# A hybrid decoder layer on eight cores: new order of the constant loads, and VectorE's SBUF operations in softmax sums, norms and output scaling put elsewhere

## The chip, the cores and the metric

The kernel runs as one launch on the 8 cores of one Trainium2 chip. Each core has five engines with queues of their own: TensorE (PE in the profile, with its weight loads as PEld), VectorE (DVE), ScalarE (ACT), GpSimd (POOL) and SyncE (SP). They read and write SBUF (128 partitions) and, all but GpSimd in this kernel, the eight PSUM banks; SP and GpSimd issue the DMA transfers. The cores do the same work on different data and don't talk to each other. The metric is the device time of the slowest core in microseconds.

## What is computed

One decoder layer on x of shape (16, 2048, 1024), in float32. `mod` are six vectors from c (shift, scale and gate for either half of the layer); every norm is an RMS norm over 1024 channels.

```python
mod = c_act @ ada_w[l] + ada_b[l]
sh1, sc1, g1, sh2, sc2, g2 = [m[:, None, :] for m in jnp.split(mod, N_MOD, axis=-1)]
u = rms_norm(h, norm_mix_pre[l]) * (1.0 + sc1) + sh1
y = hybrid_mixer(u, ...)
h = h + g1 * rms_norm(y, norm_mix_post[l])
u = rms_norm(h, norm_ffn_pre[l]) * (1.0 + sc2) + sh2
y = conv_ffn(u, ...)
h = h + g2 * rms_norm(y, norm_ffn_post[l])
```

The mixer projects u once (4872 columns) and feeds two branches. The first is windowed attention (window 128, 8 query heads, 2 key heads) with a learned sink per head in the softmax:

```python
m = jnp.maximum(jnp.max(scores, axis=-1, keepdims=True), sink)
p = jnp.exp(scores - m)
probs = p / (jnp.sum(p, axis=-1, keepdims=True) + jnp.exp(sink - m))
```

The second is a gated delta rule (4 heads of 128, chunks of 64): a short causal convolution and L2 norms of q and k, a triangular solve per chunk, a state that is carried from chunk to chunk, and `rms_norm(o, norm_w) * silu(z)` at the end. Both branches are projected, gated by sigmoids, added, and projected again. `conv_ffn` is an up-projection to 2 x 2816 columns, a causal convolution of width 3, GELU times value, and a down-projection.

## The kernel before

Each core takes two of the 16 sequences, each in four tiles of 512 tokens: eight tiles, numbered t = 0 to 7, each of four blocks b of 128 tokens. The residual x of a tile stays in SBUF (`xh`, float32). A tile passes through the mixer and then through the FFN, and while tile t is in its FFN, tile t+1 is in its mixer, so two tiles are in flight at any time.

The order of each engine is written out by hand. A step is a name with indices: `at.b.i` (attention), `dn.b.phase` (delta rule), `es.b` and `den.b` (the sink's part of the softmax sum), `xA`/`xB`/`xT` (square, scaling and transposes of the norm ahead of the mixer), `pnA`/`pnB`/`pnT` (the same ahead of the FFN), `pw.b`/`p2.b` (squares for the two norms behind mixer and FFN), `y` (scaling by that norm's factor), `dw` (down-projection), `ma`, `md`, `up` and so on. `PLACES_OF` gives each step of each engine a due time within a period, `HEAD_OF` has exceptions for single tiles, and the steps are sorted by their times. `_add_setup` does it for the start of tile 0. Nothing is reordered while the kernel runs: an engine stops at a semaphore and whatever stands behind waits too.

Steps that the change touches, with lines of the kernel before:

- **Setup.** SP issues, in this order, `cst` (256 KB), `vec` (130.5 KB), `rowb` and `cact` (8 KB each), `lm_st` (the causal mask, 448 KB), `raug`, `selsb` (49.5 KB) and two blocks of x (512 KB each) into the two buffers `xnb` (L2100 on). At the same time GpSimd issues the first four loads of the modulation weights (1 MB each; L1871) and the first four units of the projection weights. VectorE's first step casts the masks (L1539). PE then makes the modulation vectors in four groups (L910), VectorE adds them up (L1526, `mod`; L1534, `wc`), and with them the first transposed blocks of x are scaled out of PSUM into `uT`. Blocks 2 and 3 of tile 0 go through the same two buffers, so their loads wait for the transposes of blocks 0 and 1.
- **Norm ahead of mixer and FFN.** ScalarE squares a block with a sum, VectorE adds epsilon, GpSimd raises to the power -0.5 (L1937, L1941), and then the block of 1024 columns is scaled in place: even blocks by ScalarE (L1264, L1294), odd ones by VectorE (`xB`, L1569; `pnB`, L1597). PE transposes.
- **Softmax sum.** After the row maxima of a block VectorE subtracts `nsink` (es, L1687, 8 columns), ScalarE takes the exponential, VectorE adds it to the sum (den, L1708) and takes the reciprocal (L1710).
- **Norm of the delta rule's output.** VectorE sums squares, multiplies by 1/128 and adds `eqc` (L1782), GpSimd takes the power, VectorE multiplies.
- **Behind the FFN.** The first 512 columns of the down-projection are copied from PSUM to `y2s` by VectorE (`dw`, L1844), as their bank is needed. ScalarE squares `y2s` and the second half in PSUM (L1467). VectorE scales both halves by the norm's factor and by `g2w` (L1822 from SBUF, L1823 from PSUM) into one of two buffers `yt`; GpSimd adds it to `xh` in two operations of 512 columns (`po`, L2035), and SP stores the block.

## Time and profile before

| | |
|---|---|
| median of three runs | 2567.74 us (2567.69 to 2568.27) |
| the profiled execution | 2581.3 us |
| its span on core 2, the slowest | 2579.8 us |
| spans of the eight cores | 2538.7 to 2579.8 us |
| PE busy on core 2 | 2242.0 us, 87% |
| VectorE | 1624.8 us, 63% |
| ScalarE | 1435.0 us, 56% |
| GpSimd | 1280.3 us, 50% |
| DMA | 351.26 MB, mean 136 GB/s |

The times that count are those of the runs without a profile; the profiled execution is one more run, and its own time is the one to hold its rows against. Times of the rows are in us from the start of core 2's span, means of an operation in ns. The PE clock is given as the share of full speed that was granted. The chain is followed back from the last instruction to what released each step, so its shares say what the end of the span hung on; busy shares say only how much of an engine is taken.

### The profile page before, as it was taken

The numbers are of one execution on the slowest core, as the hardware profiler recorded it, in microseconds if no ns is written. First come the engines' busy times: TensorE is split into PE (matmuls) and PEld (weight loads), VectorE is DVE, ScalarE is ACT, GpSimd is POOL, SyncE is SP. The second block draws the span as 40 slices with busy tenths as digits, with TensorE's granted clock in tenths as the row PEclk, the third lists the DMA queues.
The fourth block names the chain that finished last, engine by engine and source line by source line (L and its number), as shares of the span: only waits on it lengthen the run. The fifth ranks groups of instructions, "written<-read, shape, count | busy, mean of one in ns | idle before, by whom it ended". The sixth has DMA issues, their size and how long they took to land.

```text
span 2579.8 us, 47811 instructions; the slowest of 8 cores (2538.7 to 2579.8 us)
## 1 busy us (share of the span) xinstructions
PE 2242.0 (87%) x13905; PEld 1205.9 (47%) x14138; DVE 1624.8 (63%) x3198; ACT 1435.0 (56%) x3216; POOL 1280.3 (50%) x1309
## 2 busy tenths in 40 slices
PE   2666887898879998999989998999899998997796
PEld 1334534454344554555455554555455544553342
DVE  1565557756487567865687557856687568853451
ACT  1443456744378445764578446755577447842461
POOL 0243245653476626663476436653576436663452
PEclk9877997999989998999989998999989998998787
DMA  9833573577947966475523442334523442334232
GB/s 176 167 56 67 117 140 72 93 140 195 214 94 166 207 200 171 124 196 164 176 100 127 143 167 97 140 110 154 187 83 119 153 168 93 115 114 161 94 112 76
DMA packets 60440, 351.26 MB, mean 136 GB/s; under 512 B 6899, under 2 KB 8092, under 8 KB 33308
## 3 DMA queue, kind: packets, MB, share of 16 engines
q1 hardware_dynamic: 46652, 257.69, 29.0%
q0 software_dynamic: 13536, 90.49, 20.9%
q8 instruction: 123, 2.02, 0.3%
q14 instruction: 129, 1.06, 0.1%
HBM read 390.39 MB, written 48.26 MB: 170 GB/s over the span
## 4 chain that ended last, share of the span: by engine, by line
PE 65%; DVE 13%; issue 9%; ACT 5%; DMA 4%; POOL 3%; DVEq 1%; ACTq 0%; SPq 0%; POOLq 0%
PE ps L963 31%; PE ps L1221 11%; PE ps L1198 3%; PE ps L1171 2%; PE ps L1185 2%; DVE ps L1680 2%; DVE rA L1676 2%; PE ps L1008 2%; DVE rA L1641 2%; DMA wr<-wts 1%; PE ps L953 1%; PE ps L1106 1%; PE ps L945 1%; PE ps L1120 1%; DMA rN<-selc 1%
## 5 line engine op out<-in xcount | busy, mean ns | idle before, releaser
L963 PE MATMUL ps<-uT,wr 128*128 128x512 bf16 x4785 | 1130.7, 385 | 36.3 <-DVE rA L1641 6.2
L963 PEld LDWEIGHTS ps<-uT,wr 128*128 128x128 bf16 x4928 | 472.6, 99 | 567.4 <-issue 108.5
L1221 PE MATMUL ps<-wr,rH 128*128 128x512 bf16 x1357 | 325.5, 386 | 3.7 <-DMA wr<-wts 0.5
L2050 POOL TENSOR_TENSOR rF<-rF 128x511 f32<-128x511 f32 x176 | 222.9, 1269 | 147.5 <-DVE rF L1840 123.4
L2042 POOL TENSOR_TENSOR rH<-rF 128x512 bf16<-128x512 f32 x176 | 223.5, 1271 | 128.4 <-ACT rF L1493 119.9
L1641 DVE SCALAR_TENSOR_TENSOR rA<-ps,vec,rA 128x509 f32<-128x509 f32 (+2 forms) x288 | 211.8, 746 | 68.2 <-ACT hdn L1340 48.1
L1221 PEld LDWEIGHTS ps<-wr,rH 128*128 128x128 bf16 x1408 | 135.7, 99 | 146.7 <-issue 29.5
L2035 POOL TENSOR_TENSOR xh<-xh,rH 128x512 f32<-128x512 f32 x128 | 166.1, 1318 | 35.1 <-DVE rH L1819 32.6
L1762 DVE TENSOR_TENSOR rN<-ps,mk 128x512 bf16<-128x512 f32 x192 | 130.0, 684 | 72.0 <-PE ps L1106 71.5
L1479 ACT ACTIVATE rF<-ps,vec 128x510 f32<-128x510 f32 x176 | 121.6, 691 | 78.0 <-POOL rH L2042 41.8
L1831 DVE SCALAR_TENSOR_TENSOR rF<-ps,vec,rF 128x510 f32<-128x510 f32 x176 | 130.9, 744 | 48.6 <-ACT hff L1480 48.1
L1838 DVE SCALAR_TENSOR_TENSOR rF<-ps,vec,rF 128x510 f32<-128x510 f32 x176 | 130.8, 743 | 46.1 <-ACT rF L1488 45.9
L1418 ACT ACTIVATE rN<-ps 128x512 bf16<-128x512 f32 x160 | 93.6, 601 | 112.3 <-PE ps L1116 112.3
L2022 POOL TENSOR_TENSOR rH<-rH 128x512 bf16<-128x512 f32 x64 | 73.8, 1154 | 163.5 <-DVE rH L1798 157.8
L1484 ACT ACTIVATE rF<-ps,vec 128x510 f32<-128x510 f32 x176 | 121.4, 690 | 52.0 <-PE ps L963 51.1
L1835 DVE SCALAR_TENSOR_TENSOR rF<-ps,vec,rF 128x511 f32<-128x511 f32 x176 | 131.9, 749 | 18.4
L1372 ACT ACTIVATE rA<-rA,nm 128x256 bf16<-128x256 f32 (+1 forms) x256 | 125.9, 497 | 25.3 <-DVE nm L1682 21.9
L1198 PE MATMUL ps<-wr,rH 128*128 128x512 bf16 x496 | 126.2, 409 | 12.5 <-POOL rH L2022 3.3
L2012 POOL TENSOR_TENSOR rN<-rN,half 128x4 f32<-128x4 f32 x32 | 32.8, 1025 | 197.4 <-DVE rN L1782 197.3
L1488 ACT ACTIVATE rF<-ps,vec 128x511 f32<-128x511 f32 x176 | 123.0, 699 | 6.9 <-POOL rF L2050 6.9
L1339 ACT ACTIVATE rA<-ps,vec 128x509 f32<-128x509 f32 x96 | 65.8, 686 | 106.1 <-PE ps L963 106.0
L2027 POOL TENSOR_TENSOR por<-por,half 128x1 f32<-128x1 f32 x64 | 36.8, 575 | 154.3 <-DVE por L1809 93.5
(219 smaller groups left out, 4158.9 us busy)
## 6 DMA issues: line engine op xcount, KB each, us to landing
wr<-wsc_up SPq DMA_DIRECT2D x61, 1024.0 KB, 5.1
wr<-wts POOLq DMA_DIRECT2D x54, 1024.0 KB, 13.2
wr<-wsc_dn SPq DMA_DIRECT2D x22, 1024.0 KB, 4.9
wr<-wts POOLq DMA_DIRECT2D x25, 768.0 KB, 10.7
wr<-wsc_ma SPq DMA_DIRECT2D x22, 768.0 KB, 5.2
wr<-wsc_md SPq DMA_DIRECT2D x22, 768.0 KB, 4.7
xnb<-x SPq DMA_DIRECT2D x32, 512.0 KB, 7.0
xh<-x SPq DMA_DIRECT2D x32, 512.0 KB, 6.6
```

What stands on the lines that cost most here:

```text
L963: i = mm(out=p, lhsT=wu[:, kc, c0:c0 + 128], rhs=uT[t % 2][:, kc, :], start=kc == 0, stop=kc == KC - 1)
L1198: i = mm(out=p[:, 512 * hf:512 * hf + 512], lhsT=m1[:, kc, blk(b)], rhs=wo_[:, kc, :], start=kc == 0, stop=kc == KC - 1)
L1221: i = mm(out=p, lhsT=hidT[:, fc, blk(b)], rhs=wd[:, f, :], start=fc == 0, stop=fc == NPAIR - 1)
L1372: i = fn(out=P[:, h, 0:nk], in_=sc[i_ % 2][:, e, 0:nk], func=AF.Exp, bias=nm[g % 2][:, h:h + 1], accum_out=den[g % 2][:, h:h + 1])
L1641: stt(out=acc[:, c % 2, sh:T], in0=p[:, 0:T - sh], scalar=vc(V_DNC, jt * 12 + c), in1=acc[:, c % 2, sh:T], op0=ALU.mult, op1=ALU.add).then ...
L1762: tt(out=S["Z"], in0=pb(f"y{l}"), in1=mk[:, l, :].unsqueeze(1).to_broadcast([128, 4, 128]), op=ALU.mult).then_inc(*VD.up(f"z{l}"))
L1831: stt(out=acc[:, 0, 2:T], in0=p[:, 0:T - 2], scalar=vc(V_FFC, pr), in1=acc[:, 0, 2:T], op0=ALU.mult, op1=ALU.add).then_inc(*V_up.up("g0"))
L1835: stt(out=acc[:, 0, 1:T], in0=p[:, 0:T - 1], scalar=vc(V_FFC, 44 + pr), in1=acc[:, 0, 1:T], op0=ALU.mult, op1=ALU.add).then_inc(*V_up.up(" ...
L1838: stt(out=acc[:, 1, 2:T], in0=p[:, 0:T - 2], scalar=vc(V_FFC, NPAIR + pr), in1=acc[:, 1, 2:T], op0=ALU.mult, op1=ALU.add).then_inc(*V_up.u ...
L2035: i = tt(out=xh[:, b, c0:c0 + 512], in0=xh[:, b, c0:c0 + 512], in1=yt[n % 2][:, c0:c0 + 512], op=ALU.add)
L2042: tt(out=hidT[:, pr, :], in0=ffp[pr % 3][:, 0, :], in1=ffp[pr % 3][:, 1, :], op=ALU.mult).then_inc(*G_hid.up("h"))
L2050: tt(out=acc, in0=acc, in1=fft[pr % 2][:, 1:T], op=ALU.add).then_inc(*G_up.up("v"))
```

## The change

1. **Setup.** SP issues the constants from the small to the large, and GpSimd waits for all seven before it issues any load of weights. All four blocks of x of tile 0 are loaded at once, blocks 2 and 3 into a piece of `rA` that is free at that time (`xn0`), and their steps are placed together: four squares, four scalings, eight pairs of transposes. The loads of tile 0's residual x move behind tile 0's fourth z projection.
2. **Norm scalings.** `xB` and `pnB` of odd blocks go from VectorE to ScalarE; VectorE has neither any more.
3. **Softmax sum.** es and the addition of den go from VectorE to GpSimd; the reciprocal stays.
4. **Delta rule's norm.** With `eqc` scaled by 128 once a tile, GpSimd only adds it ahead of its power, and VectorE's multiplication takes in the factor of the root of 128.
5. **Behind the FFN.** VectorE's copy out of PSUM becomes a product with `g2w`; ScalarE's square of the first half reads PSUM; VectorE's scaling of it from SBUF becomes ScalarE's scaled copy (a new step `y.p2.b` there); GpSimd adds 1024 columns at once.
6. **Order.** The tables get the new steps, and `HEAD_OF` an entry for tile 7. On PE only the step `gw.1` of tile 1 moves.

One line of a table (ScalarE's exceptions for the tile after the first):

```diff
+1:dw.0=523.443 1:dw.1=526.827 1:dw.2=526.957 1:dw.3=527.824 1:p2.0=531.503 1:p2.1=531.809 1:y.p2.0=535.048 1:p2.2=547.512 1:y.p2.1=555.103 1:p2.3=555.689
```

The places of the setup and of the residual loads:

```diff
-                    at[n, 0, i] = first + 2 + (3 if i > 1 else 0) + (1 if n == "xB" else 0) + 0.1 * i
+                    at[n, 0, i] = first + 2 + (1 if n == "xB" else 0) + 0.1 * i
...
-                    at["xT", 0, hf, k] = first + 4 + 3 * hf + 0.1 * k
+                    at["xT", 0, hf, k] = first + 4 + 0.5 * hf + 0.1 * k
...
-        pool["xA", 0, i] = first + 2 + (3 if i > 1 else 0) + 0.1 * i
+        pool["xA", 0, i] = first + 2 + 0.1 * i
...
-            sp["xl", t, b] = po["po", "p2", t - 1, b] + 9.0 if t else -1e6 + 20
+            sp["xl", t, b] = po["po", "p2", t - 1, b] + 9.0 if t else AT["ACT"]["xA", 1, 1] - 11.9
```

SP's loads of x, residual and new:

```diff
             def xl(t, b):
                 if t:
                     w.wait_ge(d_o[b], 16 * t)
+                else:
+                    w.wait_ge(*P_z.at("z", 3))
                 sp.dma_start(out=xh[:, b, :], in_=xrow(x, t, b)).then_inc(d_x[b], 16)
...
-                n = 2 * t + b // 2
-                if n:
-                    w.wait_ge(*P_xt.at("t", 4 * n - 1))
-                sp.dma_start(out=xnb[b % 2][:, :], in_=xrow(x, t, b)).then_inc(d_xn[b % 2], 16)
+                if t:
+                    w.wait_ge(*P_xt.at("t", 8 * t + 4 * (b // 2) - 1))
+                sp.dma_start(out=xnbuf(t, b), in_=xrow(x, t, b)).then_inc((d_xn0 if t == 0 and b > 1 else d_xn)[b % 2], 16)
```

ScalarE:

```diff
             def xB(t, b):
-                if b % 2 == 0:
-                    w.wait_ge(*G_xr.at("r", 4 * t + b))
-                    fn(out=xnb[0][:, :], in_=xnb[0][:, :], func=AF.Copy, scale=pn_r[:, NB + b:NB + b + 1]).then_inc(*A_xb.up("x"))
+                w.wait_ge(*G_xr.at("r", 4 * t + b))
+                fn(out=xnbuf(t, b), in_=xnbuf(t, b), func=AF.Copy, scale=pn_r[:, NB + b:NB + b + 1]).then_inc(*A_xb.up("x"))
...
             def pnB(t, b):
-                if b % 2 == 0:
-                    w.wait_ge(*G_rs.at("r", 4 * t + b))
-                    if t:
-                        w.wait_ge(*V_po.at("y", PO_NO["p2", t - 1, NB - 1]))
-                    else:
-                        w.wait_ge(*P_ada.at("t1", 5))
-                    fn(out=xn[:, b, :], in_=xh[:, b, :], func=AF.Copy, scale=pn_r[:, b:b + 1]).then_inc(*A_xn.up(f"x{b}"))
+                w.wait_ge(*G_rs.at("r", 4 * t + b))
+                if t:
+                    w.wait_ge(*V_po.at("y", PO_NO["p2", t - 1, NB - 1]))
+                    w.wait_ge(*A_yp.at("y", t * NB - 1))
+                else:
+                    w.wait_ge(*P_ada.at("t1", 5))
...
-                w.wait_ge(*V_es.at("d", g))
+                w.wait_ge(*G_es.at("d", g))
                 fn(out=es[g % 2], in_=es[g % 2], func=AF.Exp).then_inc(*A_es.up("e"))
...
-                    src, total = ps[BANK["dw", t, 1, 0, b]] if hf else y2s[:, b, :], p2_ss[:, hf, b:b + 1]
+                    src, total = ps[BANK["dw", t, hf, 0, b]], p2_ss[:, hf, b:b + 1]
...
+            def post(kind, t, b):
+                n = PO_NO[kind, t, b]
+                w.wait_ge(*G_pr.at("r", n))
+                if n > 1:
+                    w.wait_ge(*G_po.at("x", n - 2))
+                w.wait_ge(*V_y0.at("c", t * NB + b))
+                fn(out=yt[n % 2][:, 0:512], in_=y2s[:, b, :], func=AF.Copy, scale=po_r[n % 2][:, 0:1]).then_inc(*A_yp.up("y"))
```

VectorE:

```diff
-            def xB(t, b):
-                if b % 2:
-                    w.wait_ge(*G_xr.at("r", 4 * t + b))
-                    ts(out=xnb[1][:, :], in0=xnb[1][:, :], scalar1=pn_r[:, NB + b:NB + b + 1], scalar2=None, op0=ALU.mult).then_inc(*V_xb.up("x"))
...
-            def pnB(t, b):
-                if b % 2:
-                    w.wait_ge(*G_rs.at("r", 4 * t + b))
-                    if t:
-                        w.wait_ge(*V_po.at("y", PO_NO["p2", t - 1, NB - 1]))
-                    else:
-                        w.wait_ge(*P_ada.at("t1", 5))
-                    ts(out=xn[:, b, :], in0=xh[:, b, :], scalar1=pn_r[:, b:b + 1], scalar2=None, op0=ALU.mult).then_inc(*V_xn.up(f"x{b}"))
...
-                    if i_ == 3:
-                        if g > 1:
-                            w.wait_ge(*V_av.at("d", g - 2))
-                        w.wait_ge(*V_sc.at("m", n))
-                        tt(out=es[g % 2], in0=nm[g % 2], in1=nsink, op=ALU.subtract).then_inc(*V_es.up("d"))
...
-                w.wait_ge(*A_es.at("e", g))
-                w.wait_ge(*A_ex.at("p", SC_NO["at", t, b, 3]))
-                tt(out=den[g % 2], in0=den[g % 2], in1=es[g % 2], op=ALU.add).then_inc(*V_av.up("d"))
-                w.wait_ge(*V_av.at("d", g))
+                w.wait_ge(*G_de.at("d", g))
                 dve.reciprocal(out=den[g % 2], in_=den[g % 2]).then_inc(*V_av.up("r"))
...
-                    w.wait_ge(*VD.at("ss", n))
-                    w.wait_ge(*V_eq.at("e", t))
-                    stt(out=S["ss"], in0=S["ss"], scalar=1.0 / 128.0, in1=eqc[:, b, :], op0=ALU.mult, op1=ALU.add).then_inc(*VD.up("t"))
                 elif ph == 21:
                     w.wait_ge(*GN.at("rs", n))
                     w.wait_ge(*PD.at("o", n))
-                    tt(out=S["F1"], in0=pb("o"), in1=col4(S["rs"]), op=ALU.mult).then_inc(*VD.up("y1"))
+                    stt(out=S["F1"], in0=pb("o"), scalar=128.0 ** 0.5, in1=col4(S["rs"]), op0=ALU.mult, op1=ALU.mult).then_inc(*VD.up("y1"))
...
-                    w.wait_ge(*V_y0.at("c", t * NB + b))
-                    stt(out=yt[n % 2][:, 0:512], in0=y2s[:, b, :], scalar=r[:, 0:1], in1=g2w[:, 0:512], op0=ALU.mult, op1=ALU.mult)
                     i = stt(out=yt[n % 2][:, 512:1024], in0=ps[BANK["dw", t, 1, 0, b]], scalar=r[:, 0:1], in1=g2w[:, 512:1024], op0=ALU.mult, op1=ALU.mult)
...
-                cp(out=y2s[:, b, :], in_=ps[BANK["dw", t, 0, 0, b]]).then_inc(*V_y0.up("c"))
+                w.wait_ge(*A_gw.at("w", 2 * (t // NT) + 1))
+                tt(out=y2s[:, b, :], in0=ps[BANK["dw", t, 0, 0, b]], in1=g2w[:, 0:512], op=ALU.mult).then_inc(*V_y0.up("c"))
```

GpSimd:

```diff
+            def es_(t, b):
+                g = t * NB + b
+                w.wait_ge(*V_sc.at("m", SC_NO["at", t, b, 3]))
+                if g > 1:
+                    w.wait_ge(*G_de.at("d", g - 2))
+                tt(out=es[g % 2], in0=nm[g % 2], in1=nsink, op=ALU.subtract).then_inc(*G_es.up("d"))
+
+            def den_(t, b):
+                g = t * NB + b
+                w.wait_ge(*A_es.at("e", g))
+                w.wait_ge(*A_ex.at("p", SC_NO["at", t, b, 3]))
+                tt(out=den[g % 2], in0=den[g % 2], in1=es[g % 2], op=ALU.add).then_inc(*G_de.up("d"))
...
-                    w.wait_ge(*VD.at("t", n))
+                    w.wait_ge(*VD.at("ss", n))
+                    w.wait_ge(*V_eq.at("e", t))
+                    tt(out=S["ss"], in0=S["ss"], in1=eqc[:, b, :], op=ALU.add).then_inc(*GN.up("t"))
+                    w.wait_ge(*GN.at("t", n))
...
-                for c0 in (0, 512):
-                    i = tt(out=xh[:, b, c0:c0 + 512], in0=xh[:, b, c0:c0 + 512], in1=yt[n % 2][:, c0:c0 + 512], op=ALU.add)
-                i.then_inc(*G_po.up("x"))
+                else:
+                    w.wait_ge(*A_yp.at("y", t * NB + b))
+                tt(out=xh[:, b, :], in0=xh[:, b, :], in1=yt[n % 2], op=ALU.add).then_inc(*G_po.up("x"))
...
             w.wait_ge(*G_set.at("c"))
+            w.wait_ge(d_vec, 64)
+            w.wait_ge(d_msk, 48)
             ada_load(0)
             ada_load(1)
```

SP's setup:

```diff
-            sp.dma_start(out=cst[:, :], in_=consts).then_inc(d_vec, 16)
-            sp.dma_start(out=vec[:, :], in_=vecs).then_inc(d_vec, 16)
+            sp.dma_start(out=cact[:, :], in_=cT).then_inc(d_vec, 16)
             sp.dma_start(out=rowb[:, :], in_=bass.AP(rowc.tensor, 0, [[0, 128], [1, 16]])).then_inc(d_vec, 16)
-            sp.dma_start(out=cact[:, :], in_=cT).then_inc(d_vec, 16)
-            sp.dma_start(out=lm_st, in_=lmask).then_inc(d_msk, 16)
             sp.dma_start(out=raug[0:32, :], in_=relb).then_inc(d_msk, 16)
             sp.dma_start(out=selsb[0:33, :], in_=selc).then_inc(d_msk, 16)
-            xn_(0, 0)
-            xn_(0, 1)
+            sp.dma_start(out=vec[:, :], in_=vecs).then_inc(d_vec, 16)
+            sp.dma_start(out=cst[:, :], in_=consts).then_inc(d_vec, 16)
+            sp.dma_start(out=lm_st, in_=lmask).then_inc(d_msk, 16)
+            for b in range(NB):
+                xn_(0, b)
             w.wait_ge(*V_set.at("esb"))
             sp.dma_start(out=escr, in_=Esb[0:8, :]).then_inc(d_esc, 16)
             w.wait_ge(d_esc, 16)
             sp.dma_start(out=Hk, in_=bass.AP(escr.tensor, 0, [[1, 128], [NX, 8], [1, 256]])).then_inc(d_hk, 16)
-            xn_(0, 2)
-            xn_(0, 3)
```

**ScalarE at the start of the program**, from its first squares of x on. `xnb` and `rA` are blocks of x, `jk` is a waste output, `uT` is the transposed input of the projections. Before:

```order
L1259 ACTIVATE jk,pnss<-xnb 128x1024 x2
L1264 ACTIVATE xnb<-xnb,pnr 128x1024
L1275 ACTIVATE uT<-ps,mod,wc 128x256 x4
L1259 ACTIVATE jk,pnss<-xnb 128x1024 x2
L1264 ACTIVATE xnb<-xnb,pnr 128x1024
L1275 ACTIVATE uT<-ps,mod,wc 128x256 x4
```

After:

```order
L1374 ACTIVATE jk,pnss<-xnb 128x1024 x2
L1374 ACTIVATE jk,pnss<-rA 128x1024 x2
L1378 ACTIVATE xnb<-xnb,pnr 128x1024 x2
L1378 ACTIVATE rA<-rA,pnr 128x1024 x2
L1389 ACTIVATE uT<-ps,mod,wc 128x256 x8
```

The second pair of squares and the second pair of scalings stand ahead of all eight evictions now, and ScalarE has all four scalings; before it had blocks 0 and 2.

**VectorE where tile 3's norms meet the next tile's attention.** `ssc` and `por` are sums for norms, `ps` a PSUM bank. Before:

```order
L1682 TENSOR_TENSOR nm<-ps,nsink 128x2
L1652 TENSOR_SCALAR ssc<-ps 128x4
L1693 COPY rA<-ps 128x512
L1588 TENSOR_SCALAR pnr<-pnss 128x1
L1597 TENSOR_SCALAR rF<-xh,pnr 128x1024
L1807 TENSOR_SCALAR por<-pwss 128x1
L1652 TENSOR_SCALAR ssc<-ps 128x4 x2
L1708 TENSOR_TENSOR den<-den,es 128x8
L1710 RECIPROCAL den<-den 128x8
L1725 COPY rN<-ps 128x4
L1819 SCALAR_TENSOR_TENSOR rH<-ps,por,g1w 128x1024
```

After:

```order
L1790 TENSOR_TENSOR nm<-ps,nsink 128x2
L1760 TENSOR_SCALAR ssc<-ps 128x4
L1796 COPY rA<-ps 128x512
L1705 TENSOR_SCALAR pnr<-pnss 128x1
L1906 TENSOR_SCALAR por<-pwss 128x1
L1760 TENSOR_SCALAR ssc<-ps 128x4 x2
L1810 RECIPROCAL den<-den 128x8
L1825 COPY rN<-ps 128x4
L1918 SCALAR_TENSOR_TENSOR rH<-ps,por,g1w 128x1024
```

The scaling of the last block (L1597) and den's addition (L1708) are gone from between the small steps; the reciprocal stands where it stood.

**GpSimd at the same place.** Before:

```order
L1941 TENSOR_TENSOR pnr<-pnr,half 128x1 x2
L1951 TENSOR_TENSOR rA<-dqk 128x512
L1941 TENSOR_TENSOR pnr<-pnr,half 128x1
L2027 TENSOR_TENSOR por<-por,half 128x1
L1958 TENSOR_TENSOR rinv<-ssc,half 128x16
L1959 TENSOR_TENSOR pcol<-ssc,half 128x16
L1962 TENSOR_TENSOR pcol<-pcol,bcol 128x16
```

After:

```order
L2039 TENSOR_TENSOR pnr<-pnr,half 128x1 x2
L2049 TENSOR_TENSOR rA<-dqk 128x512
L2067 TENSOR_TENSOR es<-nm,nsink 128x8
L2039 TENSOR_TENSOR pnr<-pnr,half 128x1
L2141 TENSOR_TENSOR por<-por,half 128x1
L2073 TENSOR_TENSOR den<-den,es 128x8
L2056 TENSOR_TENSOR rinv<-ssc,half 128x16
L2057 TENSOR_TENSOR pcol<-ssc,half 128x16
L2060 TENSOR_TENSOR pcol<-pcol,bcol 128x16
```

es stands behind a product of the delta rule, and den's addition behind the power `pr.pw.3`.

**ScalarE behind that FFN stage**, where y is scaled for the output. Before:

```order
L1424 ACTIVATE Sbf<-Sst 128x512
L1467 ACTIVATE jk,p2ss<-ps 128x512
L1259 ACTIVATE jk,pnss<-xnb 128x1024
L1467 ACTIVATE jk,p2ss<-ps 128x512
L1421 ACTIVATE rN<-ps 128x512
L1418 ACTIVATE rN<-ps 128x512
L1259 ACTIVATE jk,pnss<-xnb 128x1024
L1421 ACTIVATE rN<-ps 128x512
L1441 ACTIVATE rH<-ps 128x512
L1264 ACTIVATE xnb<-xnb,pnr 128x1024
```

After:

```order
L1538 ACTIVATE Sbf<-Sst 128x512
L1581 ACTIVATE jk,p2ss<-ps 128x512
L1589 ACTIVATE rH<-rF,por 128x512
L1374 ACTIVATE jk,pnss<-xnb 128x1024
L1581 ACTIVATE jk,p2ss<-ps 128x512
L1535 ACTIVATE rN<-ps 128x512
L1532 ACTIVATE rN<-ps 128x512
L1374 ACTIVATE jk,pnss<-xnb 128x1024
L1589 ACTIVATE rH<-rF,por 128x512
L1535 ACTIVATE rN<-ps 128x512
L1555 ACTIVATE rH<-ps 128x512
L1589 ACTIVATE rH<-rF,por 128x512
L1378 ACTIVATE xnb<-xnb,pnr 128x1024
```

A scaled copy stands between squares and copies of the delta rule (L1535, L1555), three of the four in these rows.

## Rows read from the trace of the kernel before

**Rows 1.** The cores: the slowest.
```profile
core 2: 2579.8 us, clock 0.925
```

**Rows 2.** Windows, core 2: stretch, busy us (instructions) by engine, clock, DMA share, GB/s.
```profile
0.00:50.00 50.00, 11.13 (x46) 3.73 (x46) 3.82 (x12) 5.29 (x8) 4.87 (x15) 1.00 0.95 172
1290.00:1320.00 30.00, 21.99 (x154) 15.12 (x153) 25.61 (x57) 20.64 (x56) 23.64 (x23) 0.73 0.23 89
2500.00:2550.00 50.00, 49.65 (x188) 20.68 (x190) 12.75 (x24) 13.02 (x31) 13.21 (x11) 0.81 0.23 82
```

**Rows 3.** The page: busy time, PE in tenths of 40 slices, chain by engine.
```profile
PE 2242.0 (87%) x13905; PEld 1205.9 (47%) x14138; DVE 1624.8 (63%) x3198; ACT 1435.0 (56%) x3216; POOL 1280.3 (50%) x1309
...
PE   2666887898879998999989998999899998997796
...
PE 65%; DVE 13%; issue 9%; ACT 5%; DMA 4%; POOL 3%; DVEq 1%; ACTq 0%; SPq 0%; POOLq 0%
```

**Rows 4.** The chain in the first 80 us: start us, us, what.
```profile
59.44 9.96 DMA xnb<-x
...
78.57 2.91 PE ps L963 x7
```

**Rows 5.** The timeline of the start: start us, us, engine, line, operation.
```profile
33.26 0.63 DVE L1539 CAST mk<-rN 128x896 bf16<-128x896 f32 x1 [33.26 <-DMA rN<-selc]
...
48.48 1.89 PE L910 MATMUL ps<-rH,cactb 128*2 128x512 bf16 x8
...
52.07 0.25 DVE L1534 SCALAR_TENSOR_TENSOR wc<-mod,vec 128x8 f32<-128x8 f32 x2
```

**Rows 6.** DMA issues of the first 40 us: KB each, us to landing.
```profile
vec<-vecs SPq DMA_DIRECT2D x1, 130.5 KB, 3.2
...
cact<-cT SPq DMA_DIRECT2D x1, 8.0 KB, 18.0
```

**Rows 7.** Line L1871, the loads of the modulation weights, first 90 us.
```profile
DMA to landing us min/median/max: 13.7/23.3/33.7
```

**Rows 8.** Queues, 0 to 40 us, then 60 to 75: packets, MB, share.
```profile
q0 software_dynamic: 742, 4.97, 76.2%
...
q1 hardware_dynamic: 1436, 3.72, 77.8%
```

**Rows 9.** VectorE's groups by form: count, busy us, mean ns, idle before.
```profile
L1822 DVE SCALAR_TENSOR_TENSOR rH<-rF,por,g2w 128x512 f32<-128x512 f32 x32 | 30.1, 941 | 10.5 <-POOL por L2027 9.8 <-issue 0.4
...
L1569 DVE TENSOR_SCALAR xnb<-xnb,pnr 128x1024 f32<-128x1024 f32 x16 | 18.9, 1182 | 3.7 <-POOL pnr L1937 3.7
L1597 DVE TENSOR_SCALAR rF<-xh,pnr 128x1024 f32<-128x1024 f32 x16 | 16.0, 999 | 0.9 <-POOL pnr L1941 0.8
L1687 DVE TENSOR_TENSOR es<-nm,nsink 128x8 f32<-128x8 f32 x32 | 15.4, 481 | 3.3
...
L1782 DVE SCALAR_TENSOR_TENSOR rN<-rN,eqc 128x4 f32<-128x4 f32 x32 | 11.3, 352 | 4.4 <-DVE rN L1779 1.8
```

**Rows 10.** Groups of ScalarE and GpSimd, in the same form.
```profile
L1467 ACT ACTIVATE jk<-rF 128x512 bf16<-128x512 f32 x32 | 20.0, 624 | 22.3 <-DVE rF L1844 21.4 <-ACT jk L1467 0.4
...
L2035 POOL TENSOR_TENSOR xh<-xh,rH 128x512 f32<-128x512 f32 x128 | 166.1, 1318 | 35.1 <-DVE rH L1819 32.6 <-DVE rH L1823 2.5
...
L1906 POOL TENSOR_TENSOR cdn<-hdn,vec 128x12 f32<-128x12 f32 x24 | 5.2, 217 | 0.4 <-POOL hdn L1890 0.4
```

**Rows 11.** The timeline in the norm stage of a middle tile.
```profile
1293.10 1.29 DVE L1687 TENSOR_TENSOR es<-nm,nsink 128x8 f32<-128x8 f32 x1
...
1315.65 1.51 DVE L1597 TENSOR_SCALAR rF<-xh,pnr 128x1024 f32<-128x1024 f32 x1
```

**Rows 12.** The chain at the end of the span.
```profile
2563.01 2.61 POOL xh L2035 x2
...
2565.88 0.54 POOL por L2027
2566.42 2.49 POOL xh L2035 x2
```

526 lines of the change are left out of this document (321 added, 205 removed).

## The prediction

> **What bounds the kernel now.** I read the cores first, then the page's shares and chain, then the chain and the timeline of the first 80 us, then the place where one tile's norms meet the next tile's attention, then the end. The slowest core is core 2, 2579.8 us [rows 1]; the run itself took 2581.3 us, and the median of the three runs is 2567.7 us, 13.6 us below. A likely place of the difference is the last stage, where core 2's granted clock is 0.81 while PE is busy all the time [rows 2]. What I take off below does not touch that stage's clock, so I work out a difference in us and take it from either time.
>
> TensorE is busy 87% and the chain lies on it for 65% [rows 3]. Its row of tenths reads 9 or 8 from the thirteenth of 40 slices nearly to the end, so there only a wait that PE itself makes is worth anything. Two places are different. At the start PE is busy for 11.1 of the first 50 us [rows 2]: the first projection starts at 78.57 behind a load of x of 9.96 us [rows 4], and the chain ahead of that waits for a DMA of constants until 33.26 [rows 5]. And where one tile's norms meet the next tile's attention (1290 to 1320 us), PE is busy for 22.0 of 30 us, VectorE for 25.6, GpSimd for 23.6, and the mean clock is 0.73 [rows 2].
>
> **Start: the small loads first.** Before, VectorE's first cast (the masks) waits until 33.26 us for lmask and selc [rows 5], and ScalarE's first operation waits for cT. These are small transfers. vecs (130.5 KB), issued ahead of the large casts' data, took 3.2 us; cT (8 KB), issued one us later, took 18.0 [rows 6]. So it is the eight large transfers of GpSimd's queue that hold them up, and the change makes GpSimd wait for all seven. I expect them down at 9 us (the last is issued at about 4.5 us, plus 3.2 us, plus room for the 448 KB; bounds 7 and 13). The same order has a price: the four modulation loads start 7 us later. Their end is what counts then. The fourth took 33.7 us from its issue at 3.7 [rows 7], so it landed near 37.4.
>
> The new end by rates: in the first 40 us GpSimd's queue moved 4.97 MB in 76.2% of 40 us of engine time, 163 GB/s of written bytes; from 60 to 75 us SP's queue moved 3.72 MB in 77.8% of 15 us, 319 GB/s [rows 8]. Four modulation loads are 4.19 MB, so 25.7 us. All four loads of x now stand beside them, 2.10 MB, 6.6 us. 9 + 25.7 + 6.6 = 41.3 us, and up to 5 us more for the 1 MB bias table Hk (1.05 MB at a rate between the two): 41 to 46. I take 43.5.
>
> The trace's 8 KB load took 18.0 us beside the large ones where 130.5 KB ahead of them took 3.2. The Trainium skill, DMA: Bandwidth & Descriptors, § Queues, rings and completion order, says that a DMA engine takes turns between the rows of queues, packet by packet. By that rule a load of x would land well before the fourth modulation load and still delay it, which leaves the sum above as it is; the trace agrees in that the small load was late by 15 us and not by the 33.7 of the last large one.
>
> After the last modulation load came one step of PE, copy, transposes, add and wc: from 48.48 to 52.32, 3.8 us [rows 5]. So wc is ready at 47.3 instead of 52.3. Then VectorE's four variances (they stand behind wc in its queue, as before), a power, and the first two scalings, which both lie on ScalarE now instead of one on each. That costs one scaling more, 1.2 us. ScalarE makes four scalings in a row, 4.6 us, before its four evictions of 1.0 us, so the eighth group is out about 10.7 us after wc, and the first projection of tile 0 starts at 58. Before it started at 78.57 [rows 4]: **20.5 us**. What is gone is mainly the second load of x. Bounds: 26 us if the fourth load is in by 38, 15 us if by 49. All of it lies on the path.
>
> What is late next: the weight units. They are queued behind the modulation loads: 0.54 MB, then 1 MB each, at 163 GB/s: 46.8, 53, 60 and 66 us, with Hk perhaps 5 later. The projections need the first at 58 and the convolution's first unit at about 66: hidden. The next x block (tile 1) is asked for when the transposes end, at 57, while this queue is still full; before, such a load took 9.96 us with the queue nearly empty. ScalarE takes it just ahead of the convolution's evictions and may be held for 0 to 3 us: I take 1.5 off. The load of the residual x of tile 0 goes behind the fourth z projection; it is used some 220 us later, and SP has only x blocks behind it until then. Cost nothing; if its cover went it would be about 10 us. **Start: -19 us**, bounds -12 and -26.
>
> **Middle: VectorE's work.** Removed from VectorE are 30.1 (scaling of y), 18.9 and 16.0 (half of the norm scalings), 15.4 (es) and 11.3 us [rows 9], and den's addition, of es's width, perhaps 6: 98 us of its 1624.8. The copy of the half y becomes a product of PSUM and g2w over the same 512 columns: nothing to 2 us, I take 1.8. To ScalarE come 32 scalings of 1024 columns and 32 scaled copies of 512. No row shows those copies; a square of 512 columns takes 624 ns [rows 10], VectorE's scaling of 1024 up to 1182 [rows 9]. With 1.15 us for the wide and 0.73 for the narrow (bounds 0.6 and 1.2), 36.8 + 23.4 = 60 us. To GpSimd come 96 tiny operations of about 217 ns (20.8), and 64 additions of 1024 columns take the place of 128 of 512 at 1318 ns: one long one is above 1.32 and below 2.64; with the fixed part, the 217 ns of a 12-column one, saved, it is 2.4, so about 15 to 18 us saved. GpSimd is even [rows 10].
>
> How much of that is on the path? VectorE is 63% busy and holds 13% of the chain, about a fifth of its work; ScalarE 5 of 56% [rows 3]. 96 us x 0.2 = -20; 60 us x 0.09 = +5. Each es, sum and t now crosses to GpSimd and back. In the last stage 0.8 us lie between the end of an addition on GpSimd and the start of the next, with a power of 0.54 in it [rows 12], so a crossing is below 0.3: 96 of 0.3 at the same fifth, +6. **Middle: -9 us**, over 7 tiles about 1.3 each.
>
> One place checked by the order: at 1315.65 VectorE scaled xn's last block in 1.51 us, right after its power [rows 11]. Now it stands on ScalarE behind two exps, a copy and an exp, and would start some 1.2 us later. This tile's gain earlier in the phase (two es of up to 1.29, a scaling of 0.75 to 1.0) is larger by about 1 us. GpSimd's den stands behind pr.pw.3, a little later than VectorE had it.
>
> What the relief consists of is partly waiting: es, 8 columns wide, takes 481 ns in the mean [rows 9] and once took 1.29 us where GpSimd's addition ran beside it [rows 11]. The Trainium skill, SBUF — State Buffer, § Who interferes with whom, gives that a name: VectorE and GpSimd share a pair of ports under an exclusive lock. The trace agrees. By that rule GpSimd's additions could also get shorter as VectorE lets go; my sum counts none of that.
>
> **End.** From the last matmul GpSimd's chain sets the time: four additions of two halves, 2.5 to 2.6 us each, and the power between [rows 12]. With one long addition each it loses 4 x 0.25: **-1 us**. VectorE's half of the scaling goes beside ScalarE's, hidden under GpSimd.
>
> **Sum**: -19 - 9 = -28 with the end's 1 us rounded into it. 2581.3 - 28 = 2553 for such a profiled execution; 2567.7 - 28 = **2540 us**.
>
> **Rivals.** (1) The start stays with the transfers: everything in GpSimd's queue is 7 us late, the fourth modulation load lands at 49 to 52, and the first projection starts at 66 to 70. For it: DMA share is 0.95 in the first 50 us [rows 2]. Against: the first projection waited last for x, not for weights. Start -10, middle -9: 2549. (2) The norm phase is paced by VectorE all through. Two scalings of 1.0 and two es of up to 1.3 leave it there per tile, above 4 us; at 3 us a tile, seven tiles give 21, and with the clock back sooner some more: 2525. For it: VectorE 25.6 of 30 us busy. Against: GpSimd is busy 23.6 and ScalarE 20.6 in the same phase [rows 2]. (3) Slower: ScalarE's new scaled copy of y waits in its queue for the power and for GpSimd's addition two blocks back. Behind it stand the copies of the delta rule, on which PE waits. VectorE's wait there was 9.8 us in all [rows 9]. The like on ScalarE costs 10 us at most; it decides only from 28 us, 0.9 us for each of the 32 copies. If 16 of them hold PE for one long addition, 2.4 us, and the rest nothing, it costs 38: 2578. GPSIMD Engine Reference of the Trainium skill (§ 4.1) keeps elementwise work on VectorE, about 2x faster for two inputs; with es and den in line on GpSimd it points to this side. (4) The gains fall into slack behind the start: the first tiles have waits for weights of their own; PE's tenths read 6 to 8 with one 9 from the second to the twelfth slice, and 9 or 8 behind them [rows 3]. Then -19 at the start is given back there and only a few us stay: 2565.
>
> **Chances and range.** Forecast 0.60, (1) 0.12, (2) 0.16, (3) 0.05, (4) 0.07. Faster by over 0.2% (below 2562.6; 0.2% is about what a measurement of this kernel tells from no change): the first three, 0.88. Within 0.2%: 0.07. Slower: 0.05. The range takes the start's bounds (12 to 26), 5 us for the clock of the last stage, and reaches to (2): 2520 to 2557.
>
> **What would show it.** Masks cast near 10 us instead of 33, fourth modulation load in by 46, wc at 47, first projection at 58, no PE wait for x before it. In the norm phase VectorE's busy time of 30 us falls by 4, no 8-column operation of VectorE takes over 0.3 us, the stretch from one phase to the next shrinks by 1 to 2 us. GpSimd's addition takes 2.3 to 2.4 us. The forecast is wrong if the first projection starts after 66, if PE gets new waits for ScalarE's copies, or if later tiles grow.

## The result and the profile after

| | before | after |
|---|---|---|
| median of the undisturbed runs | 2567.7 us | 2592.5 us |
| ratio | | 1.0099 (1.0079 to 1.0119) |
| profiled execution | 2581.3 us | 2596.1 us |
| its slowest core | core 2, 2579.8 us | core 7, 2594.6 us |

The forecast was 2540 us with a range of 2520 to 2557. The changed kernel is 1% slower, about 25 us. Times near 2700 and 2800 us, which some runs of every kernel gave, come from a lower granted clock on the cores of one die and are left out here.

The cores of the kernel after, as [rows 1]. Its best core is slower than six of the eight were before:

```profile
core 6: 2567.7 us, clock 0.936
core 7: 2594.6 us, clock 0.926
```

The page of after (busy time, PE in tenths of 40 slices, chain by engine), as [rows 3]:

```profile
PE 2260.0 (87%) x14138; PEld 1213.7 (47%) x14138; DVE 1538.4 (59%) x3038; ACT 1487.8 (57%) x3280; POOL 1269.7 (49%) x1341
...
PE   3767877899679998999989998999989998998797
...
PE 61%; DVE 9%; issue 9%; ACT 8%; DMA 7%; POOL 4%; DVEq 0%; POOLq 0%; ACTq 0%; SPq 0%
```

The work went where the forecast said: VectorE has 86 us less (96 forecast: 98 removed, 1.8 added), ScalarE 53 more (60), GpSimd 11 less (about even). VectorE's part of the chain fell from 13 to 9%. The time grew all the same, so busy time is not the place to look.

**The start.** The timeline of after, as [rows 4, 5] (start us, us, engine, line, operation, what ended the idle time):

```profile
10.27 0.63 DVE L1661 CAST mk<-rN 128x896 bf16<-128x896 f32 x1 [10.27 <-DMA rN<-lmask]
...
45.11 3.57 PE L1023 MATMUL ps<-rH,cactb 128*2 128x512 bf16 x8 [1.91 <-DMA rH<-ada_w]
...
50.56 0.24 DVE L1656 SCALAR_TENSOR_TENSOR wc<-mod,vec 128x8 f32<-128x8 f32 x2
...
62.13 1.89 PE L1075 MATMUL ps<-uT,wr 128*128 128x512 bf16 x8 [1.25 <-DVE uT L1697]
...
69.95 6.07 PE L1041 MATMUL ps<-rN,cst 128*128 128x512 f32 x8 [4.04 <-DMA rN<-escr]
```

The masks are cast at 10.3 (10 forecast), the fourth modulation load is in at 45.1 (43.5), and the first projection starts at 62.1 (58) instead of 78.6. But then PE waits 4 us for the bias table. Its load is in the DMA issues of the first 60 us (KB, us to landing), beside the two rows that answer [rows 6]:

```profile
rN<-escr SPq DMA_DIRECT2D x1, 1024.0 KB, 45.4
...
vec<-vecs SPq DMA_DIRECT2D x1, 130.5 KB, 3.3
...
cact<-cT SPq DMA_DIRECT2D x1, 8.0 KB, 1.6
```

cT lands in 1.6 us instead of 18.0. The bias table takes 45.4 us, from 24.4 to 69.8. The kernel before asked for it at 47.0, had it in 19.2 us after its queue had emptied, and so had it at 66.2: asked for 23 us earlier, it lands 4 us later. So VectorE's first step of the convolution starts 11.1 us earlier (78.77 against 89.90), not 19.

**The middle.** To see where the time goes I took the starts of the same steps from the trace of every core, averaged over the eight, and subtracted the same mean of the kernel before. `cv.t` is the first convolution step of tile t on VectorE, `md.t` GpSimd's last addition of the two gated branches, `hid.t` the first and the last product of its FFN on GpSimd. Negative is ahead of before. The columns other than `after` are experiments, told of below. They were profiled on other chips, so a level is good to some 5 us (all six kernels have the same setup, and their cv.0 reads -8.6 to -12.9); the steps down a column are what counts.

```
step        after  u_mid  u_es  u_place  m_den  d_pnb
cv.0        -11.8  -10.0  -12.9   -9.9    -8.6   -8.6
md.0 last   -15.9  -14.0  -15.4  -14.9   -11.8  -14.0
hid.0 first -10.5  -14.0  -15.2   -9.7    -6.3  -13.7
md.2 last    -2.3  -11.4  -10.4   -1.9    +1.7   -8.9
hid.2 first  -1.3  -10.3   -8.3   -0.8    +2.0   -9.6
hid.2 last   +2.4  -10.0   -9.2   +1.1    +4.5   -8.2
md.3 last    +3.4   -9.9   -6.7   +4.0    +4.6   -6.4
hid.3 first  +4.7   -9.5   -3.4   +5.2    +5.1   -5.5
hid.3 last   +8.1   -9.4   -3.4   +5.5    +7.1   -5.3
hid.4 first +11.9   -7.9   +1.4   +8.9    +7.6   -5.0
hid.4 last  +20.4   -4.0   +5.5  +13.8   +14.4   -0.4
md.5 last   +19.9   -7.4   +4.5  +14.1   +11.9   -0.5
hid.5 first +19.9   -7.1   +6.0  +13.7   +11.7   -2.6
hid.5 last  +23.0   -7.1   +4.7  +13.7   +13.4   -2.6
md.7 last   +28.1   -6.5   +9.6  +19.7   +12.5   +0.6
```

`after` is 16 us ahead at the end of tile 0's mixer and 28 behind at the end of tile 7's: 44 us lost over seven tiles. In tiles 2, 3 and 5 it loses 3.1 to 3.7 us between the first and last product of the FFN, where the next tile's attention runs beside it; in tile 4 it loses 8.5, of which the setup alone (u_mid) loses 3.9 too. Another 5.4 us go in one place, between `md.0` and the first `hid.0`, where the norms of tile 0 meet the attention of tile 1. The groups of the whole span that answer [rows 9, 10] (count, busy us, mean ns, idle before):

```profile
L2150 POOL TENSOR_TENSOR xh<-xh,rH 128x1024 f32<-128x1024 f32 x64 | 150.6, 2354 | 38.0 <-DVE rH L1918 31.9 <-ACT rH L1589 4.1 <-DVE pnr L1705 1.7
L1065 PE MATMUL ps<-cst,rF 128*128 128x128 f32 x256 | 52.7, 382 | 21.7 <-ACT rF L1408 21.6 <-ACT uT L1415 0.2
...
L1408 ACT ACTIVATE rF<-xh,pnr 128x1024 f32<-128x1024 f32 x32 | 35.6, 1140 | 1.1 <-POOL pnr L2039 1.1
...
L1589 ACT ACTIVATE rH<-rF,por 128x512 f32<-128x512 f32 x32 | 23.1, 723 | 3.9 <-POOL por L2141 3.9
...
L1942 DVE TENSOR_TENSOR rF<-ps,g2w 128x512 f32<-128x512 f32 x32 | 22.0, 689 | 29.6 <-PE ps L1333 29.5
...
L2073 POOL TENSOR_TENSOR den<-den,es 128x8 f32<-128x8 f32 x32 | 6.5, 203 | 7.1 <-ACT es L1501 5.8 <-ACT rA L1486 1.2
...
L2067 POOL TENSOR_TENSOR es<-nm,nsink 128x8 f32<-128x8 f32 x32 | 6.5, 203 | 9.8 <-DVE nm L1790 9.8
L1810 DVE RECIPROCAL den<-den 128x8 f32<-128x8 f32 x32 | 6.3, 198 | 27.1 <-POOL den L2073 27.1
```

The durations are as forecast: GpSimd's long addition 2.35 us (2.4), ScalarE's scaled copy 723 ns (730). The last row is the surprise. VectorE, which had no wait there before, stands idle for 27.1 us in sum ahead of the reciprocal (0.2 us long, 32 times), waiting for den from GpSimd. The addition was its own before. The timeline of after shows one of them (block 2 of tile 6, beside the FFN of tile 5; the first row is PE ahead of it, in the norm stage):

```profile
1915.88 5.36 PE L1065 MATMUL ps<-cst,rF 128*128 128x128 f32 x24 [1.40 <-ACT rF L1408]
...
1928.11 0.21 ACT L1501 ACTIVATE es<-es 128x8 f32<-128x8 f32 x1
...
1939.51 1.26 POOL L2156 TENSOR_TENSOR rH<-rF 128x512 bf16<-128x512 f32 x1 [3.03 <-ACT rF L1615]
1940.74 1.04 POOL L2108 TENSOR_TENSOR rN<-rN 128x512 bf16<-128x512 bf16 x1
...
1941.73 0.20 POOL L2073 TENSOR_TENSOR den<-den,es 128x8 f32<-128x8 f32 x1
...
1942.04 0.20 DVE L1810 RECIPROCAL den<-den 128x8 f32<-128x8 f32 x1 [3.00 <-POOL den L2073]
...
1945.26 1.01 PE L1218 MATMUL ps<-rN 128*128 128x128 bf16 x8 [2.35 <-DVE nm L1790]
```

Everything that den needs is there at 1928.3, when the exponential ends. On GpSimd it stands behind a product of the FFN (L2156) that itself waits 3.03 us for ScalarE, and behind a product of the delta rule. VectorE is ready at 1939.04 and gets it at 1942.04. Behind the reciprocal in VectorE's queue is the next softmax step, and PE waits 2.35 us for it. Block 2 of tiles 2 to 6 waits like this, 2.7 to 3.0 us each time, 14 of the 27.1 us. The longest single wait is another, at block 0 of tile 1:

```profile
377.18 0.21 ACT L1501 ACTIVATE es<-es 128x8 f32<-128x8 f32 x1 [2.02 <-POOL es L2067]
...
386.48 2.90 POOL L2056 TENSOR_TENSOR rinv<-ssc,half 128x16 f32<-128x16 f32 x1
389.37 2.89 POOL L2057 TENSOR_TENSOR pcol<-ssc,half 128x16 f32<-128x16 f32 x1
...
392.64 0.21 POOL L2073 TENSOR_TENSOR den<-den,es 128x8 f32<-128x8 f32 x1
...
392.95 0.20 DVE L1810 RECIPROCAL den<-den 128x8 f32<-128x8 f32 x1 [6.68 <-POOL den L2073]
...
396.07 1.01 PE L1149 MATMUL ps<-identb,rA 128*128 128x128 bf16 x8 [7.07 <-DVE nm L1790]
```

The exponential has ended at 377.4; VectorE asks for den at 386.3, but GpSimd is at work on two powers of 2.9 us that stand ahead of it. PE waits 7.07 us behind the reciprocal, where its longest wait for that step was 2.2 us before. That is the 5.4 us between `md.0` and `hid.0`; u_mid, u_es and d_pnb, with den on VectorE, lose 0 to 0.3 there. Here the queue ahead is GpSimd's own work and not a wait for a third engine.

The clock of this core follows. Windows of PE alone (length, busy, clock, DMA share, GB/s), before, through the norm stage of tile 5:

```profile
1863.00:1870.00 7.00, 3.78 (x43) 0.97 0.89 364
1870.00:1884.00 14.00, 11.35 (x83) 0.53 0.01 1
1884.00:1950.00 66.00, 63.33 (x426) 1.00 0.31 105
```

and after, 27 us later:

```profile
1897.00:1911.00 14.00, 10.65 (x76) 0.52 0.13 53
1911.00:1914.00 3.00, 1.61 (x21) 0.97 0.00 0
1914.00:1921.00 7.00, 5.60 (x29) 0.54 0.00 1
1921.00:1945.00 24.00, 21.75 (x125) 0.99 0.32 111
1945.00:1948.00 3.00, 2.74 (x13) 0.55 0.00 0
1948.00:1958.00 10.00, 10.00 (x72) 0.96 0.30 107
```

Before, the clock is at its lower level (1.2 GHz) for 14 us and then back at 2.4 for good. After, it comes back for 3 us and falls again from 1914 to 1921, where PE waits 1.40 us for ScalarE's scaling of the last norm block, and from 1945 to 1948, behind the wait of 2.35. Ten more us at half the clock, 8.3 of them busy, are by estimate some 4 us of PE's work in this tile. That is the slowest core. Only three of the eight cores of after (3, 5 and 7) have these two falls there, and four of the eight before (not core 2) have a second fall of 3 us in that stage. In the mean of the eight, from `md.0` to `md.7`, the clock is at its lower level for 213 us in after, 182 in before and 195 in u_mid. So the clock can account for 15 of the 44 us at most; the rest are the waits themselves, or open.

The norm stage of a middle tile by the view of windows, shifted by the 11 us of this core, as the second row of [rows 2]:

```profile
1301.00:1331.00 30.00, 21.74 (x148) 17.04 (x146) 21.63 (x48) 22.58 (x55) 23.95 (x33) 0.60 0.22 86
```

VectorE is busy 4.0 us less there, just as forecast. PE's busy time did not change, and the clock is lower, 0.60 against 0.73 (one core; the others of after read 0.66 to 0.94 there). In the mean of eight cores this stage of tile 3, from `md.3` to the first `hid.3`, takes 1.3 us longer than before. VectorE's relief was not what PE waited for.

### The profile page after: what moved, and what is told of

The parts are those of the page before. It is cut to its first block, busy times and chain, and to the rows that moved or that the text cites. A ratio compares the mean times of both kernels' runs of the same rounds, so it can differ in the third digit from the quotient of the medians.

```text
span 2594.6 us, 48159 instructions; the slowest of 8 cores (2567.7 to 2594.6 us)
## 1 busy us (share of the span) xinstructions
PE 2260.0 (87%) x14138; PEld 1213.7 (47%) x14138; DVE 1538.4 (59%) x3038; ACT 1487.8 (57%) x3280; POOL 1269.7 (49%) x1341
## 4 chain that ended last, share of the span: by engine, by line
PE 61%; DVE 9%; issue 9%; ACT 8%; DMA 7%; POOL 4%; DVEq 0%; POOLq 0%; ACTq 0%; SPq 0%
PE ps L1075 31%; PE ps L1333 8%; DMA wr<-wts 2%; PE ps L1310 2%; PE ps L1283 2%; PE ps L1065 2%; DMA rN<-escr 2%; PE ps L1120 2%; DVE ps L1788 2%; PE ps L1218 2%; PE ps L1297 2%; DVE rA L1784 2%; PE ps L1232 1%; PE ps L1228 1%; DMA wsc_md<-wr 1%
## 5 line engine op out<-in xcount | busy, mean ns | idle before, releaser
L2156 POOL TENSOR_TENSOR rH<-rF 128x512 bf16<-128x512 f32 x176 | 223.5, 1271 | 135.5 <-ACT rF L1615 123.7
L2150 POOL TENSOR_TENSOR xh<-xh,rH 128x1024 f32<-128x1024 f32 x64 | 150.6, 2354 | 38.0 <-DVE rH L1918 31.9
L1581 ACT ACTIVATE jk<-ps 128x512 bf16<-128x512 f32 (+1 forms) x96 | 70.9, 739 | 124.7 <-DVE rF L1942 64.7
L1615 ACT ACTIVATE rF<-rF 128x512 f32<-128x512 f32 x176 | 111.3, 639 | 2.0 <-DVE rF L1932 1.8
## 6 DMA issues: line engine op xcount, KB each, us to landing
wr<-wts POOLq DMA_DIRECT2D x25, 768.0 KB, 10.3
```

What stands on the lines that cost most here:

```text
L2150: tt(out=xh[:, b, :], in0=xh[:, b, :], in1=yt[n % 2], op=ALU.add).then_inc(*G_po.up("x"))
L2156: tt(out=hidT[:, pr, :], in0=ffp[pr % 3][:, 0, :], in1=ffp[pr % 3][:, 1, :], op=ALU.mult).then_inc(*G_hid.up("h"))
```

## The experiments

All of them compute the whole result. Ratios are to the kernel before on the same chip, with their 95% intervals; 0.001 is 2.6 us; a difference of two ratios has an interval of some 6 to 10 us, more where it is said. Names with u_ take a part of the change back; those with m_ have the new setup and one or two of the moves.

**u_mid: only the new setup stays.** The steps and lines of before are put back for every move between engines.

> The changed kernel with all its moves between engines taken back (es, den, the odd norm scalings, the scaled copy of y, the delta rule's addition, the wide addition); only the new setup stays. Theory (the moves cost what the start gained, and more: the changed kernel is 11.1 us ahead at tile 0's convolution and 41 us behind at tile 7's projections): 2552 to 2560 us, 10 to 15 us below before, no second fall of the clock in the norm stage. Rival (the setup itself does it, through the order of the weight loads or the late residual load): above 2575 us.

Measured 0.9965 (0.9950 to 0.9980), 9 us below before. The setup is worth about what its lead at the first convolution is (10.0 us in the table), and 34 us of loss belong to the moves. The clock did fall a second time in the norm stage of tile 5 on the slowest core, for 3 us, which the expectation had ruled out.

**u_es: es and den's addition back on VectorE.**

```diff
+                        tt(out=es[g % 2], in0=nm[g % 2], in1=nsink, op=ALU.subtract).then_inc(*V_es.up("d"))
...
+                tt(out=den[g % 2], in0=den[g % 2], in1=es[g % 2], op=ALU.add).then_inc(*V_av.up("d"))
```

> The changed kernel with es and den's addition back on VectorE. Theory A (the reciprocal on VectorE waits for den, which stands on GpSimd behind additions of 1.27 us; VectorE waited for it 27.1 us in 15 places, PE waits 2.35 us behind it and the clock falls a third time): 2568 to 2578 us, the wait at the delta rule's y product gone in tiles 2 to 6. Theory B (the norm scalings on ScalarE are what costs): above 2586 us.

Measured 1.0028 (1.0012 to 1.0044), 18 us below the changed kernel. The column u_es loses nothing in the FFN halves of tiles 2, 3 and 5 (tile 2: -8.3 to -9.2), and 4.1 in that of tile 4, as the setup alone does. What it still loses lies between `md` and `hid`, in the norm stage (tile 3: 3.3 us), and between `hid` and the next `md` (2.5 us ahead of `md.3`).

**u_norm: the odd norm scalings back on VectorE.**

```diff
+            def pnB(t, b):
+                w.wait_ge(*G_rs.at("r", 4 * t + b))
...
+                ts(out=xn[:, b, :], in0=xh[:, b, :], scalar1=pn_r[:, b:b + 1], scalar2=None, op0=ALU.mult).then_inc(*V_xn.up(f"x{b}"))
```

> The changed kernel with the odd norm scalings (both norms) back on VectorE. Theory B (PE waits 21.6 us for ScalarE's scaling of xn and 14.6 us for that of xnb, against 14.6 and 16.6 before with 13.7 of it in the start, and the clock falls a second time 14 us after the first): 2568 to 2578 us, the second fall of the clock (7 us) gone. Theory A (es and den cost it): above 2586 us.

Measured 1.0057 (1.0033 to 1.0082), 11 us below the changed kernel, from two times only, and between what theory B and theory A gave. The second fall of 7 us is on none of its cores. Theories A and B had been put as rivals; each takes its own part.

**u_p2: the work behind the FFN back as before.**

```diff
-                tt(out=y2s[:, b, :], in0=ps[BANK["dw", t, 0, 0, b]], in1=g2w[:, 0:512], op=ALU.mult).then_inc(*V_y0.up("c"))
+                cp(out=y2s[:, b, :], in_=ps[BANK["dw", t, 0, 0, b]]).then_inc(*V_y0.up("c"))
```

> The changed kernel with the work behind the FFN as before: a copy out of PSUM and both scalings on VectorE, squares of the first half from SBUF, no scaled copy on ScalarE. Theories A and B: no more than 5 us from the changed kernel, 2586 to 2596 us. Rival C (the bank of the first half waits for ScalarE's square, and ScalarE's scaled copies hold the copies of the delta rule): 2570 to 2580 us.

Measured 1.0042 (1.0025 to 1.0060), 15 us below. That went against A and B and for C, but see b_dnp: the three parts taken back one by one give 44 us, all together 34, so they share some of it.

**u_den and u_den2: den's addition alone back on VectorE.** One kernel, measured twice on different chips.

> The changed kernel with den's addition alone back on VectorE; es stays on GpSimd. Theory A1 (what es and den cost is the reciprocal on VectorE, which stands in line for den on GpSimd, 3.0 us behind a product of the FFN; the mean of eight cores loses 3.4 us in each FFN half): the same as with both back, 2570 to 2578 us, the FFN halves of tiles 1 to 6 as in the kernel before. Rival A2 (es itself comes late on GpSimd and so the exponential and everything behind it): 2585 to 2592 us.

> The same kernel as u_den (den's addition alone back on VectorE), for a time with an interval. Theory (den's addition alone carries most of the loss; cores of undisturbed dies read 2544 to 2566 us): ratio to before 0.996 to 1.000. Rival (it is like both taken back): 1.002 to 1.005.

u_den gave 2562.1 us, a single time without an interval, beside 2566.9 to 2585.7 of before. u_den2 measured 1.0009 (0.9982 to 1.0037), 23 us below the changed kernel. Thirty-two additions of 8 columns make up most of the loss; es may stay, though the ratio lies above what the expectation gave (0.996 to 1.000).

**m_den, m_eso and m_es: the same from the other side**, on top of the setup alone: den's addition, es alone, both.

> The new setup with one move: den's addition on GpSimd (32 operations of 0.2 us); es stays on VectorE, all else as before. Theory (VectorE's reciprocal stands in line for it): the whole of what es and den together cost there (m_es, 1.0034 against 0.9965), ratio 1.001 to 1.004, VectorE's wait for den above 20 us. Rival (it takes both crossings): 0.998 or less.

> The new setup with es alone on GpSimd; den's addition on VectorE. Theory (VectorE is relieved of 15.4 us, and nothing stands in line for it long, but the relief is not on a path): within 0.15% of the new setup alone, ratio 0.995 to 0.998. Rival 1 (es relieves the norm stage as forecast, 1 us a tile): 0.993 or less. Rival 2 (es costs too): 1.000 or more.

> The new setup with es and den on GpSimd as the one move (norm scalings, y, delta rule's addition and wide addition as before). If es and den cost what taking them back gave (18 us, 3.4 us in each FFN half), 2568 to 2577 us. Rival (they cost only where GpSimd and ScalarE are also loaded with the other moves): 2556 to 2562 us.

Measured 1.0071 (1.0012 to 1.0131), 0.9973 (0.9937 to 1.0010) and 1.0034 (1.0006 to 1.0062). With den on GpSimd the setup's gain is gone and more; with es alone it is not touched. m_den came out worse than its expectation (1.001 to 1.004) and worse than m_es, which moves more; their intervals overlap. The views of waits (us in total, times, longest), the changed kernel and m_den:

```profile
DVE den L1810 <- POOL den L2073: 27.1, 15, 6.7
DVE den L1835 <- POOL den L2093: 29.4, 16, 6.8
```

29.4 us of waits, and 0.0106 or 27 us more than u_mid, give or take 16; m_es is 18 us above u_mid, u_den2 23 below the changed kernel. So den's price is some 18 to 27 us.

**u_place: den stays on GpSimd, but five of its 32 additions stand earlier in the queue**, ahead of the product of the FFN. No crossing is taken away.

```diff
+for _t in range(2, 7):
+    AT["POOL"]["den", _t, 2] = _t * PERIOD - 136.0
```

The rows of GpSimd around it, with the order of u_place: up of pair 1, den of block 2, hi of pair 1, delta rule; in the changed kernel den is the last of the four.

> The changed kernel with one thing moved: GpSimd's addition of den for block 2 of tiles 2 to 6 stands two steps earlier in its queue, ahead of a product of the FFN that waits for ScalarE. Nothing crosses less between engines. Theory (it is the place in the queue, not the crossing: the exponential of block 2 is ready 13 us before den runs, and the reciprocal waits 2.7 to 3.0 us in each of these tiles): VectorE's wait for den falls from 27 to about 12 us in sum, the FFN halves of tiles 2 to 6 lose nothing more, 2570 to 2582 us, most of the way to the kernel with den back on VectorE. Rival (the crossing itself costs, or the clock does it by chance): 2588 us or more.

Measured 1.0041 (1.0023 to 1.0059), 15 us below the changed kernel. The line of the reciprocal there:

```profile
  POOL den L2077: 13.3, 11
```

27.1 us of waits have become 13.3, and the time fell by 15 us (8 to 22 by the intervals). In the column u_place the FFN half of tile 5 loses nothing (13.7 to 13.7), and the fall of the clock behind that stretch (1945 to 1948 above) is on none of its eight cores. So for these five it is the place in the queue, not the crossing. Of the 13.3 us left, 6.7 are the wait at block 0 of tile 1, which this run does not move, and the step from `md.0` to `hid.0` is still 5.2.

**m_adddn: the delta rule's addition on GpSimd and the wide addition**, with the setup.

> The new setup with the two moves that have not been looked at: the delta rule's addition of epsilon on GpSimd and the addition of 1024 columns at once. Theory (neither stands on a path; an addition of 2.35 us for two of 1.32): within 3 us of the new setup alone, 2553 to 2560 us. Rival (the delta rule's crossing costs like den's): 2565 us or more.

Measured 0.9990 (0.9972 to 1.0008). Against u_mid that is 6 us worse, with intervals that just overlap. Six of its seven times, 2563.7 to 2573.0 us, lie where the rival had put it (2565 or more). The wide addition and this crossing give nothing, and may cost a little; which of the two is open.

**m_late: the setup with the third and fourth weight units loaded later.**

```diff
-            pool["ld", *u] = (free if i >= NSLOT else -1e6 + 1 + 0.01 * i) + 1e-4 * i
+            pool["ld", *u] = (free if i >= NSLOT else -1e6 + (1 if i < 2 else 2.5) + 0.01 * i) + 1e-4 * i
```

> The new setup alone, with the third and fourth weight units loaded after the powers of the first norm instead of right behind the modulation weights. Theory (what ends the start now is the bias table, 45.4 us from issue to landing beside GpSimd's queue, and PE waits 4.0 us for it at 69.95): the table lands near 55 us, the first convolution step of VectorE starts 4 to 6 us earlier than 78, total 2548 to 2554 us. Rival (the third unit then comes late and PE waits for it instead): convolution at the same time or later, 2556 us or more.

Measured 0.9957 (0.9940 to 0.9974). The bias table lands in 36.6 us instead of 44.6, and the first convolution is 14.1 us ahead of before instead of 10.0:

```profile
rN<-escr SPq DMA_DIRECT2D x1, 1024.0 KB, 36.6
...
64.61 3.65 PE L1057 MATMUL ps<-rN,cst 128*128 128x512 f32 x8
```

Asked for at 20.9, the table is down at 57.5 (55 expected), and PE starts on it at 64.6 without a wait, when its own work ahead of it has ended. So the table was indeed what the start had ended on. In the time the 4 us are 2 us, which is inside the interval.

**b_dn, b_dnp and d_pnb: versions with den back.** b_dn has den and both odd norm scalings back, b_dnp the work behind the FFN too (both with the late weight units); d_pnb has only den and the scalings ahead of the FFN back.

> A version meant to beat both kernels: the changed one with den's addition and the odd norm scalings back on VectorE, and the third and fourth weight units loaded late as in m_late. If the gains add (norm scalings 10.8 us on top of den's): 2545 to 2555 us. Rival (VectorE loaded again, es no longer pays): 2558 us or more.

> As b_dn, with the work behind the FFN back as it was before as well, so that only es, the delta rule's addition and the wide addition are moved, with the new setup. If y's scaled copy on ScalarE costs what taking it back gave (14.6 us against the changed kernel): 5 to 12 us below b_dn. Rival (that gain was den's wait in another dress, since a loaded ScalarE makes GpSimd's product wait longer): within 4 us of b_dn.

> The changed kernel with den's addition and the odd scalings ahead of the FFN (pnB) back on VectorE; those ahead of the mixer (xB) stay on ScalarE. Theory (PE waits up to 1.4 us for ScalarE's scaling of the last block, then the clock falls a second time, about 1 to 1.5 us a tile): as b_dn, 0.9965 to 0.999. Rival (nothing is left to gain once den is back): as u_den2, 1.000 or more.

Measured 0.9974 (0.9949 to 0.9999), 0.9996 (0.9980 to 1.0013) and 0.9956 (0.9931 to 0.9982). b_dn had been meant to add its gains up (2545 to 2555 us) and did not. b_dnp is no better than b_dn: once den is on VectorE, taking the scaled copy of y back gains nothing, so u_p2's 15 us were not the copy's own. They were not a shorter wait for den either: u_p2's reciprocals wait 27.3 us in sum, in the same places as the changed kernel's. By the mean of eight cores u_p2 gains in the stretches from the last `hid` to the next `md` (tiles 3 to 5: 5 us gained on before, where the changed kernel loses 4); why, no run shows. d_pnb against u_den2 would say what the odd scalings ahead of the FFN cost on ScalarE: 0.0053, 14 us, with intervals of 7 us on either ratio. But these are two chips, and in the profiles of d_pnb and of the first u_den the eight-core means run within 4 us of each other from `md.3` to the end. So with den back, what those scalings cost is between nothing and 14 us. PE's waits for that scaling in d_pnb:

```profile
PE ps L1072 <- DVE rF L1721: 7.8, 5, 5.7
PE ps L1072 <- ACT rF L1415: 7.4, 2, 7.0
```

15.2 us in sum, and before had as much (14.6); the changed kernel has 21.6 (L1065 above). In the norm stage of tile 5 the second fall of the clock lasts 3 us, on two of its cores, the slowest among them, and no core has a third.

**best: d_pnb with the late weight units.**

> d_pnb with the third and fourth weight units loaded late as in m_late. If the 2 us by which m_late beat the new setup alone stand: ratio 0.993 to 0.996. Rival (the first convolution starts earlier, but the time is given back at the next weight unit): 0.996 to 0.998, no better than d_pnb.

Measured 0.9957 (0.9940 to 0.9973), median 2553.3 us beside 2566.3: no better than d_pnb. Both beat the kernel before by 11 us and the changed one by 37.

## Why the prediction was wrong

**Start (-19 us, measured -9 to -12).** Right: the small loads first, masks at 10, the fourth load at 45, no second wait for x, the projection's start within 4 us. Mis-sized: the step from the last modulation load to wc, taken as 3.8 us from a step that followed on another without a gap; PE's eight matmuls took 3.57 us instead of 1.89, as the clock granted there (45 to 49 us) was 0.50 where it had been 1.00, and the step took 5.7 us. Missed: the bias table as the next thing late. It was in the sum as up to 5 us of transfer at a mean rate, and it took 45.4 us beside GpSimd's queue; PE waited 4.0 us for it. Its 19.2 us before were from a time when the queue was empty. DMA: Bandwidth & Descriptors of the Trainium skill, § Queues, rings and completion order, says that an engine alternates between queues by packet; 45.4 us here against 19.2, and 36.6 with two units out of the way, agree with that.

**Middle (-9 us, measured +34).** This is the step that failed, and its sign with it. The removed and added busy times of VectorE and ScalarE were right to within 15%. Two things were wrong in what was made of them.

The first is the term of 6 us for the crossings: 96 of 0.3 us at a fifth. The price of a crossing was taken as the hand-over between two engines, when it is the work that stands ahead in the other queue. The forecast read the order at one block, where den stands behind `pr.pw.3` and comes a little late, and took it for all. At that block it waits 0.7 us; at block 2 of the same tile it waits 2.7, and at block 0 of tile 1, behind two powers, 6.7. The runs show the price: some 18 to 27 us for den (m_es, u_den2, m_den), nothing for es (m_eso), and 15 us of den's gone with five changes of place (u_place).

The second is the relief, -20 us for 96 us off VectorE, by its share of the chain. m_eso (es away) and b_dn (y and es away) are no faster than u_mid; d_pnb, with most of the relief, is 2 us faster, inside the intervals. A share of the chain says who stood on it, not that there is a gain once he is quicker: 4.0 us less of VectorE in the norm stage left PE's busy time as it was. The scaling of the last block is late on ScalarE for the same reason as den: it stands behind two exponentials and a copy. That was in the forecast, as a start 1.2 us later that gains earlier in the phase outweigh; the gains did not arrive, and PE's waits rose by 6 to 7 us in sum. u_norm (11 us, two times) says that it costs; with den back the size is open. One of the forecast's own signs of being wrong, that later tiles grow, came true.

**The rivals.** (3), slower, had 0.05 and the wrong operation: ScalarE's scaled copy of y waited 3.9 us in all (L1589 above), where 28 were needed. Its mechanism, a moved step that holds a whole queue, was the right one. The rule of the Trainium skill's GPSIMD Engine Reference (§ 4.1) that was set beside it pointed to the right side; its reason, speed, is not what decided, as den takes 0.20 us on GpSimd (its row above). (1) had the start's size right (-10) by luck: the transfer that was late is another than the one it named, and the first projection started at 62, not 66 to 70. (4) is ruled out: u_mid keeps at the end nearly what it had at the first convolution. (2) is ruled out with the relief.

**End (-1 us).** The addition is 0.28 us shorter than two halves; nothing in the runs can show 1 us.

**Range.** It was built from sizes of gains. The only slower case was one place out of the three where a step went into a foreign queue in each block of each tile. Each of these should have been a case with its own waits.

## What to carry to other kernels

- Before a small step is moved to an idler engine, list for each of its places what stands directly ahead of it there, and what that waits for. The price is the time from its inputs being ready to its turn, less the slack of whoever waits; it repeats with every tile. Work of the new engine counts in it as much as its waits. Where the step must move, look for an earlier place in the queue: here five earlier places gave 15 us.
- Busy time taken off an engine is a gain only where the view of waits shows PE waiting for that engine's last step in that stage.
- When a start is shortened, look for the next transfer in line under the new traffic, not at its old time to landing.

## What the runs showed of the hardware

In these starts a transfer's time to landing depended more on the queues beside it than on its size: the same 1 MB bias table took 19.2, 36.6 and 45.4 us, and 8 KB took 18.0 or 1.6. Of PE's clock: on the slowest core waits of 1.40 and 2.35 us in a stage already thin came with 7 and 3 us more at the lower level (0.54 and 0.55 in the windows above), and so on two other cores of eight; where u_place took away the second wait, no core had its fall, and in d_pnb, without the first, that fall was down to 3 us on two cores. VectorE's es of 8 columns took 481 ns in the mean, 166 at the least and 1294 at the most; on GpSimd it takes 203.
